# A two-layer hybrid decoder trunk: twelve weight units per layer rounded and subtracted whole instead of in two parts

## The chip, the cores and the metric

The kernel runs on one core of one Trainium2 chip. The metric is the device time of one execution in microseconds (us), the median of several runs. One further execution was recorded by the hardware profiler; every duration of a single instruction below comes from that one.

## The reference, cut to what matters

The program computes two layers of a decoder on 256 tokens of width 1024, all in float32:

```
for l in range(2):
    x = x + 0.5 * swiglu(rms_norm(x), gate, up, down)          # FFN 1, inner width 2816
    h = rms_norm(x); z = h @ w_in[l]                           # mixer: one wide input projection
    y_a = sparse attention, y_b = pooling mixer, y_c = NSA attention
    merged = sum_b sigmoid(g_b) * (y_b @ proj_b[l])
    x = x + merged @ w_out[l]
    x = x + 0.5 * swiglu(rms_norm(x), ...)                     # FFN 2
out = rms_norm(x)
```

Nearly all arithmetic is in the products with the weights. None of it is changed.

## The kernel before, in words

**Products in three passes.** The weights come in float32, and TensorE multiplies in a rounded form (fp32r). To keep the accuracy, each operand is written as a high part (the value rounded) and a low part (the value minus the rounded one), and each product is made of three matmuls: high x high, high x low, low x high (lines 1481 to 1483, in `mm3`).

**Weight units and the ring.** The weights are a stream of 198 units of 128 x 2048 numbers (1 MB): 99 per layer, of which 33 belong to FFN 1, 33 to the mixer, 33 to FFN 2. Mixer units are numbered u = 0 to 32 here; u = 33, 34, 35 are the first units of FFN 2. There are three slots (`raw`, `whi`, `wlo`, `RING = 3`), so unit n uses the slot of unit n - 3. For each unit:

1. SyncE loads it by DMA into `raw` (line 395), once the old unit of that slot has been rounded and subtracted.
2. ScalarE (ACT) rounds it: `whi = Copy(raw)`, once the load has landed and TensorE is done with unit n - 3 (`unit_used`). Then `hi_done` is raised.
3. VectorE (DVE) subtracts: `wlo = raw - whi`, after `hi_done`; then `lo_done` is raised.
4. TensorE (PE) waits for `lo_done` and runs the matmuls.

In the loops of the FFNs steps 2 and 3 take a whole unit in one instruction (`split_in_loop`, lines 604 and 960). Everywhere else they take it in two parts of 1024 columns (`PARTS = 2`, `round_part` on line 583 and `subtract_hi` on line 965), so that DVE can begin on part 0 while ACT rounds part 1, and PE can begin on part 0 while DVE subtracts part 1.

**The mixer.** Every engine runs a list of instructions written out by hand, in a fixed order; semaphores tie the lists together. PE works through 12 column chunks of the input projection for both halves of the tokens (`chunk(c, tok)`; chunk c > 0 uses units 2c - 1 and 2c), then the three branch projections (units 23 to 28) and the output projection (units 29 to 32). Between the chunks PE places small products of the attention: transposes, scores (`batch_scores`, line 1728), values (`strip_values`, line 1776). In between ACT drains the chunks' sums (`drain_z`, `drain_gate`, lines 726 and 733), takes exponentials (`exps`, line 769), and rounds units. DVE masks scores and finds their maxima (`mask_and_max(b)`, lines 1214 and 1220), scales and turns the exponentials (`weigh(b)`, lines 1229 to 1242), picks top scores (line 1179) and subtracts units. One batch b of the attention goes PE scores -> DVE `mask_and_max(b)` -> ACT `exps(b)` -> DVE `weigh(b)` -> PE values, for eleven batches. GpSimd (POOL) rotates queries and keys (`rope`, lines 487 to 490) and builds the windows of the compression (line 568).

On DVE the order around unit 12 is: `mask_and_max(0)`, two top-score rounds, subtract unit 12, `weigh(0)`, `mask_and_max(1)`, subtract unit 13, a top-score round, the low part of the pooling output (line 1340), `mask_and_max(2)`, `weigh(1)`, `weigh(2)`, subtract unit 14, and so on to unit 16, which DVE subtracts in three pieces (lines 965, 1359, 1362).

Of the kernel before, what the change touches and what calls it, by code (L numbers as in the profile page):

```python
# [24 lines left out]
F32 = mybir.dt.float32  # L25
F32R = mybir.dt.float32r
I32 = mybir.dt.int32
ALU = mybir.AluOpType
ACT = mybir.ActivationFunctionType
# [20 lines left out]
RING = 3  # L50
CREDIT = RING
PARTS = 2
# [3 lines left out]
FFN_UNITS = 3 * FI  # L56
MIX_UNITS = 33
LAYER_UNITS = 2 * FFN_UNITS + MIX_UNITS
assert FFN_UNITS % RING == 0 and MIX_UNITS % RING == 0
PAD_UNITS = RING  # L60


C_CKV, C_IK, C_IW, C_GATE = 0, 128, 192, 196
# [63 lines left out]
def trunk(nc, x_in, pos_in, stream, small_in, w1_in, const_in, final_in, out):  # L127
    ctx = ExitStack()
    with ctx:
        def sb(name, shape, dt=F32):  # L130
            return ctx.enter_context(nc.sbuf_tensor(name, shape, dt))

        def sem(name):
            return ctx.enter_context(nc.semaphore(name))
# [3 lines left out]
        raw = [sb(f"raw{i}", [P, UNIT]) for i in range(RING)]  # L138
        whi = [sb(f"whi{i}", [P, UNIT], F32R) for i in range(RING)]
        wlo = [sb(f"wlo{i}", [P, UNIT], F32R) for i in range(RING)]  # L140
# [87 lines left out]
        hi_done = sem("hi_done")  # L228
        lo_done = sem("lo_done")
# [119 lines left out]
        def part_value(n, part, base=0):  # L349

            return base * PARTS + (n * PARTS + part + 1 + CREDIT * PARTS)
# [41 lines left out]
        def _(sp):  # L393
# [20 lines left out]
            sp.dma_start(const[:, KC_FIRST:KC], const_in[:, KC_FIRST:KC]).then_inc(const_in_sem, 16)  # L414
            n_units = L * LAYER_UNITS + PAD_UNITS

# [163 lines left out]
        def _(act):  # L580
            def round_part(s, part):
                c = slice(part * PART, (part + 1) * PART)
                act.activation(whi[s][:, c], raw[s][:, c], ACT.Copy).then_inc(hi_done, 1)  # L583

            def round_unit(s):
                for part in range(PARTS):
                    round_part(s, part)

            def split(l, at, u):
                n = at + u  # L590
                s = n % RING

                act.wait_ge(raw_in[s], (l * (LAYER_UNITS // RING) + n // RING + 1) * 16)

                act.wait_ge(unit_used, l * LAYER_UNITS + (n + 1))
                round_unit(s)

            def split_in_loop(l, i, at, u):

# [29 lines left out]
            def ffn(l, occ):  # L629
                o = l * 2 + occ  # L630
                at = occ * (FFN_UNITS + MIX_UNITS)
                if l == 0 and occ == 0:
                    act.wait_ge(unit_used, 1)
                    lift(l, 0, 0, [0])
                    act.wait_ge(first_part_in, 16)
                    act.activation(whi[0][:, 0:512], raw[0][:, 0:512], ACT.Copy).then_inc(first_hi_done, 1)
                    act.activation(whi[0][:, 512:PART], raw[0][:, 512:PART], ACT.Copy).then_inc(hi_done, 1)
                    act.wait_ge(raw_in[0], 16)
                    round_part(0, 1)
                    lift(l, 0, 0, [1])  # L640
                    split(l, at, 1)
                    lift(l, 0, 1, [0])
                    square(lift_of(l, 0), 1)
                    lift(l, 0, 1, [1])
                    act.wait_ge(raw_in[2], 16)
                    act.wait_ge(unit_used, 3)
                    round_part(2, 0)
                    act.wait_ge(small_in_sem, 16)
# [27 lines left out]
                else:  # L676
# [5 lines left out]
                    if l == L - 1:  # L682

                        act.wait_ge(x_up, 12 * L)
                        act.dma_start(gain, final_in.partition_broadcast(P)).then_inc(final_in_sem, 16)
                split(l, at, 3)
                swish(o * FI, 1, l * LAYER_UNITS + (at + 1))
                split(l, at, 4)
                round_h(o * FI + 1, 0, by_dve)
                with act.Fori(1, FI - 1) as i:  # L690
# [255 lines left out]
        def _(dve):  # L946
            steps = Steps(dve, dve_step)

            def split(l, at, u, *parts):
                n = at + u  # L950
                for part in parts or range(PARTS):

                    dve.wait_ge(hi_done, part_value(n, part, l * LAYER_UNITS))
                    subtract_hi(n % RING, part)
# [8 lines left out]
            def subtract_hi(s, part):  # L963
                c = slice(part * PART, (part + 1) * PART)
                dve.tensor_tensor(  # L965
                    wlo[s][:, c], raw[s][:, c], whi[s][:, c].bitcast(F32), ALU.subtract
                ).then_inc(lo_done, 1)
# [54 lines left out]
            def ffn(l, occ):  # L1022
                o = l * 2 + occ
                at = occ * (FFN_UNITS + MIX_UNITS)
                if l == 0 and occ == 0:
# [27 lines left out]
                        wlo[1][:, 512:PART], raw[1][:, 512:PART], whi[1][:, 512:PART].bitcast(F32), ALU.subtract  # L1053
                    ).then_inc(lo_done, 1)
                    split(l, at, 1, 1)
                    for kt in range(4):
                        lift_tile(l, 0, 1, kt)
# [54 lines left out]
                if l == 0 and occ == 0:  # L1112
                    dve.wait_ge(hi_done, part_value(2, 1))
                    subtract_hi(2, 1)
                split(l, at, 3)
                swiglu(o * FI, 1, steps.then)
                turn_h(o * FI)
                split(l, at, 4, 0)
                rest_of_h(o * FI + 1, 0, by_dve)
                split(l, at, 4, 1)  # L1120
# [948 lines left out]
```

## Time and profile before

| | |
|---|---|
| median of 3 runs | 1185.2 us (1185.12 to 1185.49) |
| the profiled execution's own time | 1184.95 us |
| its span, first to last instruction | 1183.2 us |
| PE (matmul) busy | 1174.2 us, 99% of the span |
| DVE busy | 981.1 us, 83% |
| ACT busy | 603.3 us, 51% |
| POOL busy | 75.1 us, 6% |
| mean granted TensorE clock | 0.999 |

Busy time is time in which an instruction of the engine was being executed. Matmuls are pipelined: one of 512 columns lasts 0.39 us in the records, but the next starts 0.23 us after it. A short stop of PE is therefore read from the distance of two starts, not from the busy time.

### The profile page before, as it was taken

How to read it: one execution, taken by the hardware profiler on the slowest of the kernel's cores; microseconds unless marked ns; L12 is line 12 of the kernel's file. 1: busy time of each engine (PE TensorE's matmuls, PEld its weight loads, DVE VectorE, ACT ScalarE, POOL GpSimd, SP SyncE). 2: the span in 40 equal slices, each digit the busy share in tenths (PEclk: the TensorE clock that was granted, in tenths of full speed). 3: DMA queues.
4: the chain of work that ended last, by engine and by line, in shares of the span. 5: the costliest groups of instructions: out<-in, count | busy, mean ns of one | idle time of the engine just before them, and what ended most of it. 6: DMA issues, size and time to landing. Idle time of an engine off the chain costs nothing.

```text
span 1183.2 us, 18770 instructions
## 1 busy us (share of the span) xinstructions
PE 1174.2 (99%) x6438; PEld 966.8 (82%) x6438; DVE 981.1 (83%) x2034; ACT 603.3 (51%) x931; POOL 75.1 (6%) x151
## 2 busy tenths in 40 slices
PE   9999999999999999999999999999999999999997
PEld 7888888887778888888888888888877888888886
DVE  8988887788878698888798888877889796988887
ACT  6444446556654454444464444465576545444443
POOL 5300000420000000000000000024100000000000
PEclk9999999999999999999999999999999999999999
DMA  9654554553444465455565555545543554655544
GB/s 376 233 196 176 194 193 162 193 175 115 155 168 178 178 228 183 177 208 183 207 234 192 200 190 213 184 147 193 163 132 130 208 182 162 226 183 207 201 177 155
DMA packets 37143, 223.53 MB, mean 189 GB/s; under 512 B 6752, under 2 KB 9440, under 8 KB 11232
## 3 DMA queue, kind: packets, MB, share of 16 engines
q1 hardware_dynamic: 35360, 216.36, 51.0%
q10 hardware_dynamic: 1696, 6.43, 1.6%
q8 instruction: 35, 0.57, 0.2%
q14 instruction: 20, 0.16, 0.0%
q0 software_dynamic: 32, 0.00, 0.0%
HBM read 218.58 MB, written 1.05 MB: 186 GB/s over the span
## 4 chain that ended last, share of the span: by engine, by line
PE 99%; DVE 1%; ACT 0%; issue 0%; DVEq 0%; ACTq 0%
PE G L1481 24%; PE G L1483 24%; PE G L1482 24%; PE SC L1483 3%; PE SC L1481 3%; PE SC L1482 3%; PE TO L1483 3%; PE TO L1481 3%; PE TO L1482 3%; PE SC L1728 2%; PE TO L1776 2%; PE TO L1497 1%; PE TO L1718 1%; PE TO L1827 0%; PE TO L1857 0%; PE SC L1519 0%
## 5 line engine op out<-in xcount | busy, mean ns | idle before, releaser
L1481 PE MATMUL G<-whi,xhi 128*128 128x512 f32 x1184 | 463.5, 392 | 0.5 <-DVE wlo L1033 0.3
L1483 PE MATMUL G<-whi,xlo 128*128 128x512 f32 x1184 | 457.6, 386 | 0.0
L1482 PE MATMUL G<-wlo,xhi 128*128 128x512 f32 x1184 | 457.4, 386 | 0.0
L960 DVE TENSOR_TENSOR wlo<-raw,whi 128x2048 fp32r<-128x2048 f32 x108 | 247.3, 2290 | 70.2 <-ACT whi L604 69.0
L604 ACT ACTIVATE whi<-raw 128x2048 fp32r<-128x2048 f32 x108 | 206.8, 1914 | 189.3 <-PE TO L1483 115.4
L1481 PEld LDWEIGHTS G<-whi,xhi 128*128 128x128 f32 x1184 | 222.4, 188 | 53.4 <-issue 6.6
L1483 PEld LDWEIGHTS G<-whi,xlo 128*128 128x128 f32 x1184 | 222.4, 188 | 45.7
L1482 PEld LDWEIGHTS G<-wlo,xhi 128*128 128x128 f32 x1184 | 222.5, 188 | 43.0
L965 DVE TENSOR_TENSOR wlo<-raw,whi 128x1024 fp32r<-128x1024 f32 x175 | 209.5, 1233 | 40.1 <-ACT whi L583 39.2
L583 ACT ACTIVATE whi<-raw 128x1024 fp32r<-128x1024 f32 x179 | 179.4, 1054 | 81.0 <-PE G L1483 73.7
L1078 DVE STREAM_TRANSPOSE shared_q<-shared_q 32x128 f32<-32x128 f32 x640 | 193.5, 302 | 8.3
L661 ACT ACTIVATE ybhi<-shared_q 128x512 fp32r<-128x512 f32 x40 | 25.3, 632 | 104.0 <-DVE shared_q L1078 104.0
L1481 PE MATMUL TO<-whi,ybhi 128*128 128x512 f32 x176 | 69.0, 392 | 0.0
L1481 PE MATMUL SC<-whi,ybhi 128*128 128x512 f32 x176 | 68.7, 390 | 0.0
L655 ACT ACTIVATE shared_q<-G,stat 128x256 f32<-128x256 f32 x88 | 41.8, 475 | 52.6 <-PE G L1483 48.8
L1483 PE MATMUL TO<-whi,yblo 128*128 128x512 f32 x176 | 68.6, 390 | 0.0
L1483 PE MATMUL SC<-whi,yblo 128*128 128x512 f32 x176 | 68.5, 389 | 0.0
L1482 PE MATMUL TO<-wlo,ybhi 128*128 128x512 f32 x176 | 68.5, 389 | 0.0
L1482 PE MATMUL SC<-wlo,ybhi 128*128 128x512 f32 x176 | 68.5, 389 | 0.0
L769 ACT ACTIVATE probs<-sm,stat 128x128 f32<-128x128 f32 (+1 forms) x96 | 42.5, 444 | 46.5 <-DVE stat L1220 46.5
L487 POOL TENSOR_TENSOR rot<-z,trig 128x64 f32<-128x64 f32 (+3 forms) x14 | 9.5, 676 | 756.9 <-ACT z L726 756.6
L1067 DVE SCALAR_TENSOR_TENSOR shared_q<-shared_q,stat,G 128x256 f32<-128x256 f32 x88 | 42.3, 481 | 3.1
(213 smaller groups left out, 1044.8 us busy)
## 6 DMA issues: line engine op xcount, KB each, us to landing
raw<-stream SPq DMA_DIRECT2D x200, 1024.0 KB, 4.8
gates<-w_in ACTq DMA_DIRECT2D x2, 2048.0 KB, 9.4
z<-z SPq DMA_DIRECT2D x32, 64.0 KB, 4.2
x<-x_in SPq DMA_DIRECT2D x4, 256.0 KB, 5.7
raw<-stream SPq DMA_DIRECT2D x2, 512.0 KB, 5.3
small<-small_in ACTq DMA_DIRECT2D x2, 414.5 KB, 3.2
const<-const_in SPq DMA_DIRECT2D x1, 690.0 KB, 11.4
z<-zkv SPq DMA_DIRECT2D x32, 16.0 KB, 2.1
```

Source lines behind the costliest of these rows:

```text
L583: act.activation(whi[s][:, c], raw[s][:, c], ACT.Copy).then_inc(hi_done, 1)
L604: act.activation(whi[s][:, :], raw[s][:, :], ACT.Copy).then_inc(hi_done, PARTS)
L655: act.activation(tg[:, tok, :], G[tok][:, 0:FCH], ACT.Tanh, scale=rs_half[:, tok : tok + 1]).then_inc(tanh_done, 1)
L661: act.activation(hThi[j].rearrange("p k t -> p (k t)"), turned, ACT.Copy).then_inc(ht_hi_done, 1)
L769: ins = act.activation(p[:, hh * w : hh * w + n], sm[:, hh * w : hh * w + n], ACT.Exp, scale=0.125, bias=negmax[:, hh : hh + 1], accum_out ...
L960: dve.tensor_tensor(wlo[s][:, :], raw[s][:, :], whi[s][:, :].bitcast(F32), ALU.subtract).then_inc(lo_done, PARTS)
L965: dve.tensor_tensor(wlo[s][:, c], raw[s][:, c], whi[s][:, c].bitcast(F32), ALU.subtract).then_inc(lo_done, 1)
L1067: dve.scalar_tensor_tensor(h[:, tok, :], h[:, tok, :], rs_sq[:, tok : tok + 1], G[tok][:, FCH : 2 * FCH], ALU.mult, ALU.mult).then_inc(h_d ...
L1078: ins = dve.transpose(turned[32 * c : 32 * c + 32, :, :, r, :], blocks[32 * r : 32 * r + 32, :, :, c, :])
L1481: pe.matmul(o, ahi, bhi, start=first, stop=False)
L1482: pe.matmul(o, ahi, blo, start=False, stop=False)
L1483: return pe.matmul(o, alo, bhi, start=False, stop=last)
```

## The change

A list names the units u = 5 to 12 and u = 30 to 33 of each layer. For these, ACT's `split` issues one rounding of 128 x 2048 instead of two of 128 x 1024, and DVE's `split` issues one subtraction instead of two. Each whole instruction waits for what its parts waited for, and raises its semaphore by two at its end. The waits of PE and of SyncE are as before.

```diff
+WHOLE_UNITS = [FFN_UNITS + u for u in (*range(5, 13), *range(30, 34))]
...
                 act.wait_ge(unit_used, l * LAYER_UNITS + (n + 1))
-                round_unit(s)
+                if n in WHOLE_UNITS:
+                    act.activation(whi[s][:, :], raw[s][:, :], ACT.Copy).then_inc(hi_done, PARTS)
+                else:
+                    round_unit(s)
...
             def split(l, at, u, *parts):
                 n = at + u
+                if n in WHOLE_UNITS:
+                    s = n % RING
+                    dve.wait_ge(hi_done, part_value(n, PARTS - 1, l * LAYER_UNITS))
+                    dve.tensor_tensor(
+                        wlo[s][:, :], raw[s][:, :], whi[s][:, :].bitcast(F32), ALU.subtract).then_inc(lo_done, PARTS)
+                    return
                 for part in parts or range(PARTS):
```

## Rows read from the trace of the kernel before

**Rows 1.** Busy time by stretch: stretch us, length; PE, PEld, DVE, ACT, POOL; clock; DMA.
```profile
15.00:1167.00 1152.00, 1151.98 (x6347) 949.34 (x6346) 961.52 (x1979) 587.43 (x896) 71.59 (x140) 1.00 0.53 188
```

**Rows 2.** Costliest groups of the page: count, then busy us, mean ns, idle before.
```profile
L960 DVE TENSOR_TENSOR wlo<-raw,whi 128x2048 fp32r<-128x2048 f32 x108 | 247.3, 2290 | 70.2 <-ACT whi L604 69.0
L604 ACT ACTIVATE whi<-raw 128x2048 fp32r<-128x2048 f32 x108 | 206.8, 1914 | 189.3 <-PE TO L1483 115.4
...
L583 ACT ACTIVATE whi<-raw 128x1024 fp32r<-128x1024 f32 x179 | 179.4, 1054 | 81.0 <-PE G L1483 73.7
```

**Rows 3.** Timeline, ACT, units 12 to 16: start us, length us, count, idle before.
```profile
261.47 1.99 ACT L583 ACTIVATE whi<-raw 128x1024 fp32r<-128x1024 f32 x2
...
270.46 0.40 ACT L769 ACTIVATE probs<-sm,stat 128x128 f32<-128x128 f32 x1 [3.68 <-DVE stat L1220]
...
277.13 0.31 ACT L769 ACTIVATE cmp_probs<-sm,stat 128x15 f32<-128x15 f32 x1 [0.51 <-DVE stat L1220]
...
279.48 1.99 ACT L583 ACTIVATE whi<-raw 128x1024 fp32r<-128x1024 f32 x2
...
291.50 0.51 ACT L769 ACTIVATE probs<-sm,stat 128x256 f32<-128x256 f32 x1 [4.03 <-DVE stat L1220]
```

**Rows 4.** Timeline, DVE, the same stretch.
```profile
262.62 2.36 DVE L965 TENSOR_TENSOR wlo<-raw,whi 128x1024 fp32r<-128x1024 f32 x2 [1.53 <-ACT whi L583]
264.89 0.20 DVE L1229 RECIPROCAL fac<-stat 128x8 f32<-128x8 f32 x1
...
274.48 1.66 DVE L1340 SCALAR_TENSOR_TENSOR yblo<-TO,small,ybhi 128x256 fp32r<-128x256 f32 x4 [0.47 <-ACT ybhi L861]
...
280.88 2.32 DVE L965 TENSOR_TENSOR wlo<-raw,whi 128x1024 fp32r<-128x1024 f32 x2
...
293.61 0.18 DVE L1229 RECIPROCAL fac<-stat 128x4 f32<-128x4 f32 x1 [2.14 <-ACT probs L769]
...
299.13 0.68 DVE L1359 TENSOR_TENSOR wlo<-raw,whi 128x512 fp32r<-128x512 f32 x1
```

**Rows 5.** Timeline, PE: first matmul on unit 14, and two around unit 16's second part.
```profile
282.83 0.39 PE L1481 MATMUL G<-whi,xhi 128*128 128x512 f32 x1
...
299.57 0.39 PE L1483 MATMUL G<-whi,xlo 128*128 128x512 f32 x1
299.87 0.50 PE L1481 MATMUL G<-whi,xhi 128*128 128x512 f32 x1
```

**Rows 6.** Timeline, second layer: DVE at unit 12, PE at unit 16's second part.
```profile
846.63 2.36 DVE L965 TENSOR_TENSOR wlo<-raw,whi 128x1024 fp32r<-128x1024 f32 x2 [1.53 <-ACT whi L583]
...
883.89 0.50 PE L1481 MATMUL G<-whi,xhi 128*128 128x512 f32 x1
```

**Rows 7.** Timeline, unit 8: ACT's DMA issue and rounding, DVE after it, PE.
```profile
229.78 0.70 ACTq L819 DMA_DIRECT2D kvcT<-kvcT  x1
230.90 2.01 ACT L583 ACTIVATE whi<-raw 128x1024 fp32r<-128x1024 f32 x2 [3.22 <-PE G L1483]
...
235.74 0.35 DVE L1166 TENSOR_SCALAR work<-sm,z 128x256 f32<-128x256 f32 x1 [1.31 <-ACT sm L749]
...
236.55 0.39 PE L1481 MATMUL G<-whi,xhi 128*128 128x512 f32 x1
```

**Rows 8.** Timeline, unit 32: ACT's rounding, PE's first matmul on it.
```profile
396.71 2.01 ACT L583 ACTIVATE whi<-raw 128x1024 fp32r<-128x1024 f32 x2 [4.93 <-PE G L1483]
...
401.89 0.39 PE L1481 MATMUL G<-whi,xhi 128*128 128x512 f32 x1
```

**Rows 9.** Timeline behind units 10 and 11: DVE's last GELU step, PE's turn.
```profile
253.21 0.28 DVE L1323 SCALAR_TENSOR_TENSOR iqT<-iqT 64x128 f32<-64x128 f32 x1
...
256.14 0.33 PE L1849 MATMUL TO<-const,iqT 64*128 64x64 f32 x2
```

**Rows 10.** Timeline: DVE on unit 9 beside POOL, and POOL beside unit 12.
```profile
238.53 2.76 DVE L965 TENSOR_TENSOR wlo<-raw,whi 128x1024 fp32r<-128x1024 f32 x2
...
264.11 1.45 POOL L487 TENSOR_TENSOR rot<-z,trig 128x256 f32<-128x256 f32 x1 [20.29 <-ACT z L726]
```

## The prediction, made before the changed kernel was run

> **What bounds the kernel now.** I read the busy times of the page, then busy time by stretch, the page's costliest groups, and last the timelines of ACT, DVE and PE side by side in the first mixer (200 to 425 us). In the stretch from 15 to 1167 us PE is busy for 1151.98 of 1152.00 us [rows 1], at full clock: nothing that ACT or DVE saves can shorten that stretch, except where PE makes a short stop that the busy time hides. Such stops show in the distance of two starts. Matmuls follow each other at 0.23 us; at unit 16, part 1, the next start comes 0.30 us after 299.57, at 299.87, just after DVE's piece of 299.13 + 0.68 = 299.81 us [rows 4, 5]. There PE stands for 0.07 us, and its matmul is 0.50 long instead of 0.39, the mark of a restart. So the kernel is bound by PE, but at this one place of each layer it is also exactly bound by DVE [rows 5, 6]. The change can gain next to nothing, and it can lose wherever it makes DVE later than PE can bear.
>
> **The change part by part.** Twelve units per layer, 24 in all.
>
> *What one instruction is worth.* On ACT a pair of parts takes 1.99 to 2.01 us [rows 3, 7, 8], a whole unit 1.91 [rows 2]: 0.09 less. On DVE the pair takes 2.36 [rows 4], the whole 2.29 [rows 2]: 0.07 less. That is 24 x 0.09 = 2.2 us of ACT and 24 x 0.07 = 1.7 us of DVE, none of it on PE. I count it at nothing: PE's own work hides it, and it returns only in a chain that PE waits for.
>
> *What the missing overlap costs.* Where DVE stood ready and waited for ACT, it could start after 1.05 us of rounding [rows 2]; now it starts after 1.91. The subtraction ends 1.91 - 1.05 - 0.07 = 0.79 us later. Where DVE is behind ACT anyway (units 5, 9, 30), it starts when it did and saves 0.07. Unit 31 lies between, about 0.2 late. Units 6, 7, 8, 10, 11, 12, 32 and 33 have the full delay.
>
> *Is each unit still ready for PE?* I take the tight ones.
> - Unit 32: rounding from 396.71 to 398.62, hand-off 0.10, subtraction to 401.01; PE wants it at 401.89 [rows 8]. Spare 0.88 us.
> - Unit 8: unit 7 is 0.79 late, so the transposes that follow it and ACT's DMA issue behind them move from 229.78 to 230.57; the issue takes 0.70, and ACT's rounding moves from 230.90 to about 231.3. It ends at 233.2, the subtraction at 235.6. PE wants it at 236.55: spare 0.9. DVE's next step (235.74) waits for ACT's relu, which hangs on PE, so the delay ends there [rows 7].
> - Units 10 and 11 delay the GELU steps twice, 1.6 us together: DVE's last one from 253.21 to 254.8, ending 255.1. PE uses it at 256.14: spare 1.0. `mask_and_max(0)` starts after PE's scores, later still, and takes no harm [rows 9].
> - The other chosen units had over 2 us of spare when whole, by the same working, except unit 6 (1.3). PE's waits cost 0 there. The loads by SyncE behind these units start up to 0.8 later and had more than 5 us of spare.
>
> *Unit 12, where I see the loss.* ACT rounds from 261.47, so DVE began at 262.62 after 1.53 us of idling [rows 3, 4]. Whole: the rounding ends at 261.47 + 1.91 = 263.38, DVE begins at 263.48, ends at 265.77, and its next instruction moves from 264.89 to 265.68: +0.79. PE needs unit 12 itself only at 268.55. But behind it on DVE stand `weigh(0)` and `mask_and_max(1)`, and from there a chain runs back and forth between DVE and ACT in which neither waits for PE: ACT waits for DVE's maxima at 270.46, 277.13 and 291.50 (3.68, 0.51 and 4.03 us), DVE for ACT at 274.48 and 293.61 (0.47 and 2.14) [rows 3, 4]. I find no wait for PE in either list between 265 and 299, so nothing swallows the 0.79.
>  First point: unit 14. DVE subtracts it from 280.88, its first half ready after some 1.2 us at 282.07; PE takes it at 282.83. Spare 0.76, now 0.03 too little: a restart of about 0.1, which the next point contains.
>  Second point: unit 16. DVE's piece now ends at 299.81 + 0.79 = 300.60 and PE, which stood there already, starts at 300.66 instead of 299.87. PE is 0.79 us late and has no spare time anywhere to make it up.
>  After that, PE, DVE and ACT are late by the same amount and meet as before. Layer 2 shows the same rows at 846.63 and 883.89, 584.0 us after the first layer's [rows 4 to 6]: again 0.79.
>
> *The sum.* 2 x 0.79 = 1.58 us for unit 12, minus 0 for the work saved, plus 0 for the other eleven units. Bounds of the first term: 0, if a link of the chain has spare time that these rows don't show; 2 x (0.79 + 0.58) = 2.74 if POOL takes its share too (below). I take 1.58, since each link was followed. The profiled execution would go from 1184.95 to 1186.5 us; the median of the runs shown lies 0.25 above it, which gives 1186.8.
>
> *A rule weighed.* The Trainium skill, "Perfetto Trace Analysis", section "Optimizing Scalar/DVE Operations", says that larger instructions raise throughput on a saturated engine, because each carries a fixed access overhead, about 60 ns on DVE. The pairs here agree with it in size (0.07 us). By that rule alone the chain would be faster by 24 x 0.06 = 1.4 us, as an estimate; the same section says that where DVE causes bubbles elsewhere, smaller instructions may finish work sooner, and the stop at 299.87 is such a bubble.
>
> **The rivals.**
> 1. *Absorbed.* The 0.79 us is swallowed between 265 and 299, for instance by a wait of ACT or DVE for PE that I overlooked. For it: DVE idles 2.14 us at 293.61. Against it: that idling is for ACT, which itself waits for DVE. Time: 1185.2, or 0.1 less if unit 16 comes no later.
> 2. *Faster.* The shorter instructions pull the chain forward. It would need chosen units inside 265 to 299, where DVE is what PE waits for; units 13 to 16 are not chosen. At most 0.07 us of idling at 299.87 plus 0.11 of restart per layer can go: 0.4 us, 1184.8.
> 3. *Slower than I say, over the bound.* POOL and DVE get in each other's way: beside POOL's window steps DVE's pair on unit 9 took 2.76 instead of 2.36 us, and POOL's first rotation beside unit 12 runs from 264.11 to 265.56, 0.58 us past DVE's pair, which ends at 264.98 [rows 4, 10]. It now starts in the middle of DVE's whole instruction. If DVE has to wait for it as well, 0.58 us come on top at unit 12, twice: 1186.8 + 1.2 = 1188.0. It decides from 0.4 us more per layer, for then the change is over 2.4 us. Against it: before, POOL also started while DVE was subtracting (part 1, 263.76 to 264.98) and DVE was not longer for it; POOL was held and released behind it, and the whole instruction should repeat that 0.79 later.
>  The Trainium skill, "SBUF — State Buffer", section "SBUF: two separate sides", has a rule of this kind: DVE with two SBUF inputs and GpSimd share a port pair as an exclusive lock, and whoever comes first keeps it for the whole instruction. By it DVE, which starts at 263.48, holds the pair, and POOL pays; DVE pays only the steps right behind, as it does before.
> 4. *Another unit too late.* Units 8, 32 or the GELU step have 0.9 to 1.0 us of spare. A stop there would need an error of mine of that size, and would then cost what exceeds it, 0.3 us or so: 1187.4 for two layers.
>
> **How the numbers follow.** A measurement of this kernel tells about 0.2% (2.4 us) from no change. Forecast (unit 12's chain, 1186.8): 0.60. Absorbed: 0.17. Faster by the saved work: 0.04, of which nearly all stays within 0.2%. POOL's share: 0.11. Another unit late: 0.08, mostly within the bound. So faster by over 0.2%: 0.02; slower by over 0.2%: 0.12; within: 0.86. The range for 8 in 10 runs from the absorbed case, 1185.0 (its 0.1 and the scatter of the runs below 1185.2), to 1188.2 (the same above the POOL case).
>
> **What would show it.** In the profile after: DVE's subtraction of unit 12 starts near 263.5 and the reciprocal behind it near 265.7; ACT's exponentials move from 270.46 to 271.2; DVE's piece of unit 16 moves to 299.9; PE's matmul at 299.87 stands at 300.7 with a wait of some 0.8 us before it, part of it perhaps shown at unit 14; the same 584.8 us later. If the exponentials at 270.46 move and the matmul at 299.87 does not, the chain has a gap that I missed. If PE stops at 236.55 or 401.89, my spare times are wrong. I am wrong altogether if the time falls below 1185.0 or rises above 1188.2.

## The result, and the profile after

| | before | after |
|---|---|---|
| median of 13 runs | 1185.12 us (1184.82 to 1185.52) | 1187.65 us (1187.23 to 1188.18) |
| the profiled execution's own time | 1184.95 us | 1188.08 us |
| its span | 1183.2 us | 1186.3 us |

The ratio is 1.0021, 95% interval 1.0014 to 1.0028: 2.5 us slower. The forecast was +1.6 us, 1186.8, within 1185.0 to 1188.2; the measured 1187.65 lies inside the range, 0.85 us above the forecast.

The page after: busy time of each engine, the group of the whole subtractions and that of a step of POOL's rotation (count, then busy us, mean ns, idle before). Lines of the kernel have moved: 1481 to 1483 are now 1491 to 1493, the whole rounding is 598, the whole subtraction 958.

```profile
PE 1176.0 (99%) x6438; PEld 966.7 (81%) x6438; DVE 980.5 (83%) x2010; ACT 601.3 (51%) x907; POOL 83.2 (7%) x151
...
L958 DVE TENSOR_TENSOR wlo<-raw,whi 128x2048 fp32r<-128x2048 f32 x24 | 55.4, 2310 | 32.1 <-ACT whi L598 31.6
...
L488 POOL TENSOR_TENSOR rot<-z,trig 128x64 f32<-128x64 f32 (+3 forms) x14 | 16.5, 1176 | 753.3 <-ACT z L730 753.0
```

ACT and DVE do each a little less than before (603.3 and 981.1 us then). POOL, whose work is the same, is busy 8 us longer (75.1 us then), and the step of its rotation shown here lasts 1176 ns in the mean, where it was 676: a first sign that its instructions were held up. The next lines show what PE waited for (us in total, times, longest). Before the change this list held only waits in the first 15 us.

```profile
PE SC L1529 <- DVE ychi L1442: 1.5, 1, 1.5
PE G L1491 <- DVE wlo L1369: 0.9, 2, 0.5
PE TO L1728 <- POOL z L491: 0.3, 2, 0.2
PE G L1491 <- DVE wlo L1051: 0.3, 1, 0.3
```

Two waits are new, each once per layer: one for DVE's piece of unit 16 (line 1369) and one for POOL (line 491). The first answers to [rows 5, 6]; here PE's timeline at units 14 and 16 and in layer 2 (start us, length us, idle before):

```profile
283.93 0.39 PE L1493 MATMUL G<-whi,xlo 128*128 128x512 f32 x1
284.28 0.50 PE L1491 MATMUL G<-whi,xhi 128*128 128x512 f32 x1
...
301.20 0.39 PE L1493 MATMUL G<-whi,xlo 128*128 128x512 f32 x1
302.05 0.50 PE L1491 MATMUL G<-whi,xhi 128*128 128x512 f32 x1 [0.47 <-DVE wlo L1369]
...
887.15 0.50 PE L1491 MATMUL G<-whi,xhi 128*128 128x512 f32 x1 [0.48 <-DVE wlo L1369]
```

The distance of two starts at 302.05 is 0.85 us, where it was 0.30 [rows 5]. At 284.28 it is 0.35, where it was 0.22, and the matmul is 0.50 long, the mark of a restart: its successor comes some 0.1 us later than the usual 0.23.

Since all 6438 matmuls are in both traces, the start of each can be set against its start before. Behind the opening it changes by more than 0.05 us only at these places. "Turn" is a transpose by PE, and the "merge" is the sum of the gated branches, whose transpose waits for DVE:

| place (us before) | what PE waits for | layer 1 | layer 2 |
|---|---|---|---|
| first 13 us | loads and DVE, opening | +0.86 | |
| 214.4 / 798.4, turn of the index keys | POOL | +0.38 | +0.39 |
| 282.8 / 866.9, unit 14, with the restart | DVE | +0.23 | +0.21 |
| 299.9 / 883.9, unit 16 | DVE | +0.56 | +0.56 |
| 387.1 / 971.1, merge behind unit 30 | DVE | -0.05 | -0.05 |

Units 14 and 16 make 0.79 and 0.77 per layer, the turn 0.38: with the merge 2.2 us. The opening's 0.86 us is that of this one execution, which was 0.43 us above its median; at 20 us the profiled executions of the twelve kernels below stood -0.13 to +0.66 us against the same execution of before.

The chain behind unit 12, to hold against [rows 3, 4]: ACT, then DVE (start us, length us, idle before).

```profile
262.80 1.90 ACT L598 ACTIVATE whi<-raw 128x2048 fp32r<-128x2048 f32 x1
...
272.62 0.40 ACT L773 ACTIVATE probs<-sm,stat 128x128 f32<-128x128 f32 x1 [4.51 <-DVE stat L1230]
```
```profile
264.82 2.29 DVE L958 TENSOR_TENSOR wlo<-raw,whi 128x2048 fp32r<-128x2048 f32 x1 [2.42 <-ACT whi L598]
267.03 0.20 DVE L1239 RECIPROCAL fac<-stat 128x8 f32<-128x8 f32 x1
...
276.63 1.66 DVE L1350 SCALAR_TENSOR_TENSOR yblo<-TO,small,ybhi 128x256 fp32r<-128x256 f32 x4 [0.48 <-ACT ybhi L865]
...
295.79 0.18 DVE L1239 RECIPROCAL fac<-stat 128x4 f32<-128x4 f32 x1 [2.15 <-ACT probs L773]
...
301.31 0.68 DVE L1369 TENSOR_TENSOR wlo<-raw,whi 128x512 fp32r<-128x512 f32 x1
```

PE stood 1.32 us later than before on reaching this place. ACT's rounding is late by just that (261.47, now 262.80: 1.33), DVE's reciprocal by 2.14 and its piece of unit 16 by 2.18. Unit 12 adds 0.82 us at once, and 34 us later, at the piece of unit 16, it is 0.86; the idle times of DVE for ACT between (0.48, 2.15) are the same as before (0.47, 2.14), so none of them swallows any of it.

And the place that I had not priced, unit 5. Before: POOL's rotation of the index queries, and PE's turn of the index keys, which waits for it.

```profile
209.62 1.30 POOL L488 TENSOR_TENSOR rot<-z,trig 128x64 f32<-128x64 f32 x1
210.89 1.30 POOL L489 TENSOR_TENSOR rot<-z,trig 128x64 f32<-128x64 f32 x1
212.26 1.32 POOL L490 TENSOR_TENSOR z<-rot 128x128 f32<-128x128 f32 x1
```
```profile
213.91 0.61 PE L1798 MATMUL TO<-small,ckvT 128*128 128x128 f32 x4
214.35 0.38 PE L1718 MATMUL TO<-const,ikd 128*128 128x128 f32 x2
```

After: POOL, DVE, PE.

```profile
205.40 0.40 POOL L540 COPY ikd<-z 128x256 f32<-128x256 f32 x1
...
211.80 1.30 POOL L490 TENSOR_TENSOR rot<-z,trig 128x64 f32<-128x64 f32 x1
213.17 2.38 POOL L491 TENSOR_TENSOR z<-rot 128x128 f32<-128x128 f32 x1
```
```profile
210.17 2.75 DVE L975 TENSOR_TENSOR wlo<-raw,whi 128x1024 fp32r<-128x1024 f32 x2
212.84 2.40 DVE L958 TENSOR_TENSOR wlo<-raw,whi 128x2048 fp32r<-128x2048 f32 x1
```
```profile
214.84 0.61 PE L1808 MATMUL TO<-small,ckvT 128*128 128x128 f32 x4
215.61 0.44 PE L1728 MATMUL TO<-const,ikd 128*128 128x128 f32 x2 [0.17 <-POOL z L491]
```

POOL's last addition starts at 213.17 while DVE is in the whole subtraction of unit 5 (212.84 to 215.24), and ends at 215.55, 0.31 us after DVE does. With a subtraction in two parts the same addition took 1.32 us. PE starts its turn 0.06 us after the addition's end.

PE does not read what this addition writes. The turn reads `ikd`, the index keys, which POOL had copied by 205.80; but it waits for the second count of `roped`, and that is the one which the queries' last addition raises (the copy raises the first). PE's list, cut:

```
                wait_roped(2)
                turn("ik", [ikd[:, tok, :, :].rearrange("p a d -> p (a d)") for tok in range(TOKS)])
                chunk(2, 1)
                turn("iq", pairs_of(C_IQ, range(2)))
```

The turn that does read the rotated queries, `"iq"`, starts at 221.36, 5.8 us after the addition's end. By the program, the first count would do for the keys and the second could be waited for ahead of `"iq"`; whether the price of unit 5 then goes was not tried.

### The profile page after: what moved, and what is told of

Its sections match the earlier page's. It is cut to its first block, busy times and chain, and to the rows that moved or that the text cites. A ratio compares the mean times of both kernels' runs of the same rounds, so it can differ in the third digit from the quotient of the medians.

```text
span 1186.3 us, 18736 instructions
## 1 busy us (share of the span) xinstructions
PE 1176.0 (99%) x6438; PEld 966.7 (81%) x6438; DVE 980.5 (83%) x2010; ACT 601.3 (51%) x907; POOL 83.2 (7%) x151
## 4 chain that ended last, share of the span: by engine, by line
PE 88%; DVE 6%; ACT 3%; issue 1%; POOL 1%; DMA 1%; SPq 0%; DVEq 0%; ACTq 0%
PE G L1491 21%; PE G L1493 21%; PE G L1492 21%; PE SC L1493 3%; PE SC L1491 3%; PE SC L1492 3%; PE TO L1493 3%; PE TO L1491 3%; PE TO L1492 3%; ACT probs L773 1%; PE TO L1786 1%; DVE wlo L958 1%; DVE sm L1224 1%; PE SC L1738 1%; ACT whi L598 1%
## 5 line engine op out<-in xcount | busy, mean ns | idle before, releaser
L970 DVE TENSOR_TENSOR wlo<-raw,whi 128x2048 fp32r<-128x2048 f32 x108 | 247.4, 2291 | 69.5 <-ACT whi L608 68.3
L975 DVE TENSOR_TENSOR wlo<-raw,whi 128x1024 fp32r<-128x1024 f32 x127 | 151.5, 1225 | 19.0 <-ACT whi L584 18.4
L584 ACT ACTIVATE whi<-raw 128x1024 fp32r<-128x1024 f32 x131 | 131.3, 1054 | 48.1 <-PE G L1493 40.2
L958 DVE TENSOR_TENSOR wlo<-raw,whi 128x2048 fp32r<-128x2048 f32 x24 | 55.4, 2310 | 32.1 <-ACT whi L598 31.6
L488 POOL TENSOR_TENSOR rot<-z,trig 128x64 f32<-128x64 f32 (+3 forms) x14 | 16.5, 1176 | 753.3 <-ACT z L730 753.0
```

What stands on the lines that cost most here:

```text
L958: dve.tensor_tensor(wlo[s][:, :], raw[s][:, :], whi[s][:, :].bitcast(F32), ALU.subtract).then_inc(lo_done, PARTS)
L970: dve.tensor_tensor(wlo[s][:, :], raw[s][:, :], whi[s][:, :].bitcast(F32), ALU.subtract).then_inc(lo_done, PARTS)
L975: dve.tensor_tensor(wlo[s][:, c], raw[s][:, c], whi[s][:, c].bitcast(F32), ALU.subtract).then_inc(lo_done, 1)
```

## The experiments

All twelve were timed beside the kernel before, in three groups (its median 1185.0 to 1185.3 us). Each 95% interval is about 0.0009 to either side of the ratio, 1.1 us. A difference below that is not shown by the medians; it is read from the traces, one profiled execution of each kernel.

**Unit 12 alone.** `WHOLE_UNITS` split in two lists, one for ACT and one for DVE, so that each side can be chosen.

```diff
+WHOLE_HI = [FFN_UNITS + u for u in [12]]
+WHOLE_LO = [FFN_UNITS + u for u in [12]]
```

> Unit 12 alone is whole (rounding and subtraction), in both layers. Theory A (two delays of one place each: unit 12's chain, and GpSimd held off by unit 5's long subtraction): the turn of the index keys between the chunks (before: 214.35 us) comes with no wait; PE is first late at unit 14's first matmul (by 0.1 to 0.2) and at unit 16's second part, in sum 0.79 per layer; 1.6 us in all, about 1186.7. Rival B (the loss is spread over all twelve units): a twelfth of 2.5 us, 0.2 us. Rival C (the opening is slower in every kernel changed this way): 0.9 us more than A before 15 us are over.

Measured: 1187.07 against 1185.10, ratio 1.0017 (1.0008 to 1.0026). No wait at the turn; PE falls back 0.22 at unit 14 and 0.52 at unit 16, the same in layer 2:

```profile
301.04 0.50 PE L1493 MATMUL G<-whi,xhi 128*128 128x512 f32 x1 [0.42 <-DVE wlo L1371]
```

One unit of twelve brings most of the loss: rival B falls. The opening cost 0.3, not 0.9 (rival C). The 0.4 us over the 1.6 expected stands at one place, the entry of layer 2; see the last section.

**Unit 5 alone** (both lists `[5]`).

> Unit 5 alone is whole. Theory A: GpSimd's fourth step of the rotation of the index queries lasts about 2.4 us instead of 1.3, because it is held off until DVE's whole subtraction is over; PE's turn of the index keys, which waits for a GpSimd step counted behind it, comes 0.3 to 0.4 us late in each layer; nothing at units 14 and 16. In all +0.8 us, about 1185.9. Rival B: 0.2 us and no wait at the turn. The prediction as made: 0.

Measured: 1185.80, ratio 1.0006 (0.9997 to 1.0015), +0.7 us. PE falls back 0.38 and 0.41 us, at the turns and nowhere else; POOL's addition takes 2.38 us.

**The ten others** (both lists 6 to 11 and 30 to 33).

> The ten other units (6 to 11 and 30 to 33) are whole; 5 and 12 stay in parts. Theory A: no stop of PE anywhere that the kernel before lacks, and 0.05 us less per layer at the merge behind unit 30: 1185.1, between -0.2 and +0.2 us. Rival B: ten twelfths of 2.5 us, +2.1. Rival C: +0.9 in the opening.

Measured: 1184.76, ratio 0.9998 (0.9989 to 1.0007). After the opening, PE's difference to before changes by over 0.05 us at two matmuls only, both at the merge behind unit 30, 0.06 us in its favour each. Ten of the twelve units are free.

**Unit 5, ACT alone whole, and DVE alone whole.** First `WHOLE_HI = [5]`, `WHOLE_LO = []`:

> Unit 5 alone: ACT rounds it in one instruction, DVE subtracts it in two parts as before. Theory A, where the length of DVE's instruction does the harm: no loss, GpSimd's fourth step stays near 1.3 us, 1185.1. Rival D, where the later rounding does it: the same 0.3 to 0.4 us per layer as with unit 5 wholly in one, 1185.9.

Measured: 1185.21, ratio 1.0000 (0.9991 to 1.0009). POOL's addition is back at 1.32 us, the turn does not wait, and PE falls back nowhere:

```profile
212.48 1.32 POOL L492 TENSOR_TENSOR z<-rot 128x128 f32<-128x128 f32 x1
```

Then `WHOLE_HI = []`, `WHOLE_LO = [5]`:

> Unit 5 alone: ACT rounds it in two parts, DVE subtracts it in one instruction. Theory A, where the length of DVE's instruction holds off GpSimd: the same as with unit 5 wholly in one: GpSimd's fourth step lasts about 2.4 us, PE's turn of the index keys is 0.3 to 0.4 us late in each layer, 1185.9. Rival D (the later rounding): nothing.

Measured: 1185.77 against 1185.00, ratio 1.0008 (0.9999 to 1.0017). POOL, then PE:

```profile
212.15 2.38 POOL L492 TENSOR_TENSOR z<-rot 128x128 f32<-128x128 f32 x1
```
```profile
214.58 0.44 PE L1730 MATMUL TO<-const,ikd 128*128 128x128 f32 x2 [0.17 <-POOL z L492]
```

The two medians would not tell these kernels apart for certain, but the traces do: PE falls back 0.4 us per layer at the turn in the second and not in the first. At unit 5 the length of DVE's one instruction does the harm, by way of POOL; the rounding has no part in it.

**Unit 12, ACT alone whole** (`WHOLE_HI = [12]`, `WHOLE_LO = []`).

> Unit 12 alone: ACT rounds it in one instruction, DVE subtracts it in two parts. Theory A, where at unit 12 the late start of the subtraction does the harm: DVE's first part starts 0.86 us later than before, the pair then takes 2.36 us, and everything behind it is 0.86 late: PE late by 0.86 per layer at units 14 and 16, 1.7 us in all. Rival D, where the length of DVE's one instruction does it, as at unit 5: nothing.

Measured: 1187.48 against 1185.26, ratio 1.0020 (1.0011 to 1.0029): +2.2 us, 1.1 per layer, more than with unit 12 wholly in one (0.8 in the traces). The late start alone is enough, so theory A holds in kind; its size was off by 0.25 us per layer, and DVE's line tells why:

```profile
263.78 2.89 DVE L977 TENSOR_TENSOR wlo<-raw,whi 128x1024 fp32r<-128x1024 f32 x2 [2.39 <-ACT whi L599]
```
```profile
264.32 1.26 POOL L489 TENSOR_TENSOR rot<-z,trig 128x256 f32<-128x256 f32 x1 [20.20 <-ACT z L731]
```

The pair takes 2.89 us instead of 2.36. POOL's rotation, which runs until 265.58, gets in between the two parts: the second one starts at 264.92 and lasts 1.75 us instead of 1.22. DVE gets 0.27 of that back in the next steps, which POOL then no longer stretches.

**A step moved, and what I had misread.** The subtraction of unit 15 from behind `mask_and_max(3)` to behind `mask_and_max(4)`, alone, with unit 12 whole, and with the ten:

```diff
-                    if k == 1:
+                    if k == 2:
                         split(l, at, 15)
```

> The kernel before with one step of DVE's list moved: the subtraction of unit 15 stands behind mask_and_max(4), where DVE idles 2.1 us, instead of behind mask_and_max(3). Theory A (the chain between DVE and ACT sets when unit 16 is ready): mask_and_max(4) comes some 0.8 us earlier, the stop of PE at 299.87 us and the restart behind it go: 0.07 + 0.11 us per layer, 0.36 in all, 1184.8. Rival E (PE sets that time itself): no change there.

> Unit 12 whole as in the kernel with unit 12 alone, and the subtraction of unit 15 moved behind mask_and_max(4). Theory A: the chain has 0.8 us of spare time that the late unit 12 uses up, so at unit 16 PE stops at most as before; at unit 14, which lies ahead of the moved step, PE is still late by 0.1 to 0.2. In all +0.4 us, 1185.5, against +1.9 with unit 12 alone. Rival F (unit 12's loss comes about in another way, such as GpSimd's rotation beside it): +1.6 to +1.9 as without the move.

> The ten units other than 5 and 12 whole, and the subtraction of unit 15 moved behind mask_and_max(4). Theory A: the 0.1 of the ten and the 0.36 of the move add up: -0.4 to -0.6 us, 1184.6, faster than both kernels if more than the scatter.

Measured: 1185.19, ratio 0.9998 (0.9989 to 1.0007); 1187.13, ratio 1.0015 (1.0006 to 1.0024); 1185.03, ratio 0.9997 (0.9988 to 1.0006). All three expectations of theory A fail. For the first and the third the traces say it more clearly than the medians: PE's stop at unit 16 is still there, two starts 0.31 us apart (299.49 and 299.80 with the move alone). With unit 12 whole, DVE around the place that unit 15 left:

```profile
286.17 0.17 DVE L1232 TENSOR_SCALAR stat<-stat 128x4 f32<-128x4 f32 x1
288.49 0.18 DVE L1241 RECIPROCAL fac<-stat 128x4 f32<-128x4 f32 x1 [2.14 <-ACT probs L774]
...
292.83 0.17 DVE L1232 TENSOR_SCALAR stat<-stat 128x4 f32<-128x4 f32 x1
292.91 2.35 DVE L977 TENSOR_TENSOR wlo<-raw,whi 128x1024 fp32r<-128x1024 f32 x2
295.18 0.17 DVE L1241 RECIPROCAL fac<-stat 128x4 f32<-128x4 f32 x1
```

DVE's idle time only changed places. Behind `mask_and_max(3)` as behind `mask_and_max(4)` it must wait some 2.2 us for ACT's exponentials of the batch; unit 15 had filled the first of the two waits and now fills the second. A step that stands in such a wait is not in the chain, though no idle time shows before or behind it.

**Two steps swapped.** `mask_and_max(1)` ahead of `weigh(0)`, so that ACT's exponentials of batch 1 run while DVE does `weigh(0)`:

```diff
                 split(l, at, 12)
+                mask_and_max(1)
                 weigh(0)
...
-                mask_and_max(1)
                 split(l, at, 13)
```

> The kernel before, but on DVE mask_and_max(1) stands directly behind unit 12, ahead of weigh(0). ACT then takes the exponentials of batch 1 some 2.5 us earlier, and DVE's wait of 0.47 us at 274.48 goes, with the 0.5 us by which GpSimd's rotation stretches weigh(0). Theory A (the chain DVE-ACT from unit 12 to unit 16 sets when PE goes on at 299.87): DVE's piece of unit 16 comes 0.5 to 1.0 us earlier, the stop and the restart there go, 0.18 us per layer; 0.36 in all, 1184.8. Rival E (that time is set elsewhere, by PE's scores or ACT): DVE's piece stays near 299.1.

> Unit 12 whole, and mask_and_max(1) ahead of weigh(0). Theory A: the spare time won by the swap (0.5 to 1.0 us) takes up the 0.79 us by which unit 12 is late, so that PE stops at unit 14 no more and at unit 16 by 0.3 us at most: between -0.2 and +0.3 us per layer, 1185.3 in all. Rival F (unit 12's loss does not pass through this chain): +1.9 us as with unit 12 alone, 1187.1.

> The whole change but for unit 5, and mask_and_max(1) ahead of weigh(0). Theory A: both causes are gone, so eleven whole units cost nothing: as with unit 12 whole and the swap, less 0.1 us for unit 30: 1185.2, between 1184.5 and 1185.7. If a cause is left that the single units don't show: 1186 or more.

Measured: the swap alone 1184.83 against 1185.00, ratio 0.9998 (0.9989 to 1.0007); with unit 12 whole 1185.81, ratio 1.0006 (0.9997 to 1.0015); with all but unit 5 whole 1185.29, ratio 1.0002 (0.9993 to 1.0011).

What the swap does on DVE, first alone, then with unit 12 whole:

```profile
265.90 0.29 DVE L1214 CUSTOM_DVE_ANT_0 sm<-SC,const 128x128 f32<-128x128 f32 x1 [0.84 <-issue]
```
```profile
263.66 2.29 DVE L960 TENSOR_TENSOR wlo<-raw,whi 128x2048 fp32r<-128x2048 f32 x1 [2.42 <-ACT whi L599]
265.98 0.29 DVE L1226 CUSTOM_DVE_ANT_0 sm<-SC,const 128x128 f32<-128x128 f32 x1
...
267.78 0.45 DVE L1232 TENSOR_SCALAR stat<-stat 128x8 f32<-128x8 f32 x1
```

Put directly behind unit 12, `mask_and_max(1)` comes 0.84 us too early: it needs the scores that PE computes until 265.84 (264.68 + 1.16). That is why the swap alone brings next to nothing (0.05 us per layer in the trace at unit 16), against theory A's expectation of 0.18: the place is now set by PE, and the 0.84 us of idling eats what the order wins. But it is also just the spare time that unit 12's delay needs. With unit 12 whole, DVE ends the subtraction at 265.95 and goes on at 265.98, 0.08 us later than with the swap alone where the profiles' openings differ by 0.08 themselves. What is left of the delay, 0.28 us, is in the last line: POOL's rotation now stretches this step (0.45 instead of 0.17). PE is no longer late at unit 14 and loses 0.24 and 0.23 us at unit 16 instead of 0.8:

```profile
300.27 0.50 PE L1493 MATMUL G<-whi,xhi 128*128 128x512 f32 x1 [0.15 <-DVE wlo L1371]
```

That a change of DVE's order and nothing else takes 0.55 us per layer off unit 12's price shows that the price is paid through this chain. The 1185.81 is 0.5 us over the expected 1185.3, of which 0.36 us stands at the entry of layer 2 (last section). The eleven whole units with the swap still lose 0.25 and 0.22 us at unit 16 and nothing elsewhere, so the expectation that they cost nothing holds only within the scatter: 2.4 us less than the changed kernel, 0.3 above the kernel before. None of the twelve beats the kernel before by more than it scatters.

## Why the prediction was right, and what it missed

- *PE bounds the kernel, what ACT and DVE save is worth nothing.* Right: 24 instructions fewer on each, and the ten free units gave 0.06 us per layer, at the merge, where DVE's 0.07 comes back.
- *The durations.* 1.91 and 2.29 us were forecast; the groups show 1.90 to 1.92 and a mean of 2.31.
- *Unit 12.* Right in place, direction and size: 0.79 us per layer forecast; 0.79 and 0.77 in the changed kernel's trace, 0.8 with unit 12 alone. At unit 14 I had put the restart at 0.1; it and the wait make 0.2, which unit 16's sum contains, as I had said. The rival "absorbed" is out by the kernel with unit 12 alone and by the swap.
- *The spare times of the other units.* PE waited for the subtraction of none of them. For units 8 and 32, 0.9 and 0.88 us had been forecast; the ends of DVE's subtractions and PE's starts after give 0.81 and 0.85. For unit 6, 1.3 forecast, 0.95 after; see the last section. Unit 9 was read wrongly, at no cost: it was to start when it did before, but it starts at 240.46, 0.6 us late beyond PE's own delay. Beside the whole subtraction of unit 8 a step of POOL takes 2.02 us instead of 0.74, the POOL steps behind it then run beside DVE's index scores, and these take longer (2.06 us for three where it was 1.91, and 0.75 for the one ahead of them, 0.35 before).
- *The term that was missing: "plus 0 for the other eleven units".* Unit 5 costs 0.38 us per layer. I had asked of each whole unit when DVE starts it, when it ends and when PE wants it. I had not asked whom the instruction keeps waiting while it runs, nor on which count PE waits for that engine. The rival with POOL had the mechanism and not the place: it was put at unit 12, where POOL's rotation did grow to 2.37 us but nobody waits for it, and with DVE as the one who pays. At unit 5 POOL pays, and PE waits for POOL's count, though not for its data.
- *The rule of the Trainium skill that I had weighed* ("SBUF — State Buffer", section "SBUF: two separate sides": whichever of DVE with two SBUF inputs and GpSimd comes first keeps the port pair for its whole instruction). These traces agree with it on both sides: POOL's addition of 1.32 us takes 2.38 behind a subtraction of 2.40 us, and DVE's pair of 2.36 us takes 2.89 when POOL comes in between its parts. Taken seriously for every whole subtraction that POOL ran beside in the trace before, units 5, 7, 9 and 12, it would have led to unit 5. In the changed kernel POOL is held up beside units 6 and 8 as well.
- *What stays open.* The traces' places add up to 2.2 us and the medians differ by 2.53. The remaining 0.3 us may be the opening, whose scatter (0.8 us among the twelve kernels' profiled executions) is larger; the runs don't tell.

## What to carry to other kernels

On engines that are off the bound, one instruction in place of two saved less than a tenth of a microsecond here (0.07 us on DVE, 0.09 on ACT), and where it took away the overlap of two stages it cost 0.8 us. Ask of each place whether the second engine stood waiting for the first part, and follow the list behind it until something waits for the bounding engine. Then ask the other question, whom a long instruction keeps out: next to GpSimd a subtraction in two parts was also a door in the middle. Where the bounding engine waits for a count, look at which instruction raises it: here PE waited for a later one than it needed. Whether a step lies in a chain cannot be told from its own lines; take it out in thought and see whether the wait behind it grows by the same amount.

## What was not expected of the hardware

Two starts of DVE were late by some 0.35 us with nothing in the profile to wait for, each at one instruction, and at a different one for different programs. In the changed kernel it is the subtraction of unit 6 in layer 1: ACT's rounding ends at 220.84 and DVE starts at 221.31, 0.47 us later, where 0.1 us is the rule. The other three kernels in which unit 6 is whole show the same 0.46 to 0.47 us at the same instruction.

```profile
218.92 1.92 ACT L598 ACTIVATE whi<-raw 128x2048 fp32r<-128x2048 f32 x1 [2.45 <-PE G L1493]
```
```profile
221.31 2.29 DVE L958 TENSOR_TENSOR wlo<-raw,whi 128x2048 fp32r<-128x2048 f32 x1 [5.21 <-ACT whi L598]
```

It costs nothing there but 0.35 of unit 6's spare time. In the three kernels in which unit 12 alone is whole on both engines it falls on DVE's first step of layer 2, which PE waits for:

```profile
594.50 0.47 PE L1493 MATMUL G<-whi,xhi 128*128 128x512 f32 x1 [0.38 <-DVE xlo L1001]
```

PE is 0.36 us late there in all three, and with it the sums close: 2 x 0.8 + 0.36 = 1.96 us for unit 12 alone (measured 1.97), 2 x 0.24 + 0.36 = 0.84 with the swap (0.81). In the other kernels that step is on time. What makes it late was not tried, so the cause is open.
